# A two-layer decoder step on eight cores: 24 slab projection, gathered values of group 2, a ring of six weight buffers, eight resident masks

## The diff under test

- Startup: `con` chunks come first; the first gate Z is computed chunk by chunk with C and H; the two gates of the first chunk are taken in halves of k. The squares of x for the first norm are no longer made on the transposed tokens and summed by matmuls with ones: 15 tiles of x in rows (a new input) are loaded, and ScalarE and VectorE each square and sum them in one instruction per tile.
- For channel blocks 1 to 7, two chunks share the walk over a slab.
- The output projection takes its two last chunks in one pass (24 slabs), and the values of group 0 for the two first chunks (2 slabs) are computed behind it, ahead of gate and queries. The norms of the last chunk are computed during the queries. Queries are split without their norm; its factor is applied to the gates and to the table of the rotation.
- Weights: a ring of six buffers in place of three; `w_lo` is written in place of `w_raw`, and a load waits for the products of slab i - 6.
- Attention: 8 masks stay resident (before: 16 loads in a ring of four); group 2's scores are four matmuls per entry, one for each 32 rows, so that masking is one instruction in place of five and a reduction; scores are made three entries ahead; group 2's values are summed once for four entries; VectorE gates from PSUM. VectorE's split of a weight slab stands ahead of the rotation for some key slabs.

```diff
-RAW, SPLIT = 3, 3
+RING, SPLIT = 6, 3
...
+PASSES = [(0,), (1,), (2, 3)]
...
+        w_raw = [at(f"w_raw{b}", [P, KT, P], end + 4 * D * b) for b in range(RING)]
+        w_lo = [at(f"w_lo{b}", [P, KT, P], end + 4 * D * b, F32R) for b in range(RING)]
...
             def load_raw(i):
-                if i >= RAW:
-                    sp.wait_ge(s_wlo, i - RAW + 1)
+                if i >= RING:
+                    sp.wait_ge(s_acc, LAST_UNIT[i - RING] + 1)
...
+            def products(whats, slab, operands, ready=None, steps=None):
+                for k in range(KT):
+                    for out, (hi, lo, _) in zip(outs_of, operands):
+                        nc.tensor.matmul(out, w_hi[b][:, k, :], hi[:, k, :], start=(k == 0), stop=False)
+                    for out, (hi, lo, _) in zip(outs_of, operands):
+                        nc.tensor.matmul(out, w_hi[b][:, k, :], lo[:, k, :], start=False, stop=False)
+                    for out, (hi, lo, _) in zip(outs_of, operands):
+                        last = nc.tensor.matmul(out, w_lo[slab % RING][:, k, :], hi[:, k, :], start=False, stop=(k == KT - 1))
...
-                    for c in range(NU):
-                        one(GATE_C, c, U_CHUNKS, "C")
-                        if c > 0:
-                            x_spread(c - 1)
-                        one(GATE_H, c, U_CHUNKS, "H")
-                        x_sum(c)
+                    first_chunk()
+                    one(GATE_Z, 0, H_CHUNKS, "Z")
+                    for c in range(1, NU):
+                        one(GATE_C, c, U_CHUNKS, "C", {3: lambda: x_spread(1)}.get(c))
+                        one(GATE_H, c, U_CHUNKS, "H", {3: lambda: x_spread(2), 4: lambda: x_spread(3)}.get(c))
+                        if c < NCON:
+                            one(GATE_Z, c, H_CHUNKS, "Z", {2: lambda: x_spread(0)}.get(c))
...
+            for n in range(KT - 1):
+                out_a_pair(n, during_pair.get(n))
+            out_a(2, KT - 1, None, 0)
+            out_a(3, KT - 1, lambda: after_sum(2), 6)
...
+            for n in range(KVH):
+                for c in range(NCON - 1):
+                    pe.wait_ge(s_hnlo, KT * (c + 1))
+                    kv(("v", 0, n, c), SLAB_VE + n,
...
-                nc.tensor.matmul(b[:, 0:SUB], q_rows[:, 2, n, j, :], k_t2[:, n, 0:SUB], start=True, stop=True).then_inc(s_score, 1)
+                by_class = k_t2[:, n, 0:SUB].rearrange("p (b c q) -> p c b q", c=RES, q=BLOCK // RES)
+                for c in range(RES):
+                    rows = slice(BLOCK * c, BLOCK * (c + 1))
+                    last = nc.tensor.matmul(b[rows, :], q_rows[:, 2, n, j, rows], by_class[:, c], start=True, stop=True)
...
                 for c in range(RES):
-                    cols = slice(BLOCK * c, BLOCK * (c + 1))
-                    last = nc.tensor.matmul(out[:, cols], v_rows[:, VTILE[2, c], mine],
-                                            probs_t[b][:, 4 * P + BLOCK * c:4 * P + BLOCK * (c + 1)], start=False,
-                                            stop=(c == RES - 1))
+                    rows = slice(BLOCK * c, BLOCK * (c + 1))
+                    last = nc.tensor.matmul(bank_of[:, :].rearrange("p (j r) -> p j r", j=BATCH)[:, :, rows],
+                                            v_rows[:, VTILE[2, c], mine], class_t[x % 2][:, :, rows], start=False,
+                                            stop=(c == RES - 1), skip_group_check=True)
...
+            def row_squares(t):
+                x = rows[t % ROWS][0:m, :]
+                nc.scalar.activation(x, x, ACT.Square, accum_out=ssq[0:m, t:t + 1]).then_inc(s_ssq[0], 1)
...
-            for i in range(SLAB_V[1] + RAW + 3, SLAB_O + RAW + 1):
+            for i in range(SLAB_V[1] + RING, SLAB_O + RING - 2):
                 load_raw(i)
-            for m in range(MASK_RING, len(MASK_OF)):
-                load_mask(m)
-            for i in range(SLAB_O + RAW + 1, SLAB_O + RAW + 3):
-                load_raw(i)
```

More of the change, by code:

```diff
@@ L91 @@
 SPARE = PREFIX
+OUT_R = 520
 Y_AT = [("rest", SPARE, SPARE + CHUNK)] + H_CHUNKS[1:]
@@ L162 @@
 NORM_END = NU + 2 * NH
+ROWS = 5
+ROW_TILES = [(c, x, min(P, last - first - P * x)) for c, (_, first, last) in enumerate(U_CHUNKS) for x in range(3)]
 STEPS = 4
@@ L574, in _, with product @@
         def _(pe):
-            def product(what, slab, hi, lo, n, ready, between=None):
+            def product(what, slab, hi, lo, n, ready, between=None, at_k=KT // 2):
                 u_n, b = UNIT[what], slab % SPLIT
@@ L583, in product @@
                 for k in range(KT):
-                    if k == KT // 2 and between is not None:
+                    if k == at_k and between is not None:
                         between()
@@ L604, in norm_spread @@
                 pe.wait_ge(s_newton, STEPS * (i + 1))
+                if i < NU:
+                    if i >= 2:
+                        pe.wait_ge(*norm_used(i - 2))
+                    for x in range(3):
+                        m = ROW_TILES[3 * i + x][2]
+                        last = nc.tensor.matmul(rstd(i)[:, P * x:P * x + m], roots[0:m, i % 2, 0, x:x + 1].to_broadcast([m, P]),
+                                                ident[0:m, 0:m], start=True, stop=True)
+                    last.then_inc(s_spread, 1)
+                    return
                 for x, first in enumerate(norm_starts(n)):
@@ new lines, in together @@
+                def together(g, chunks, name):
+                    for first in range(0, len(chunks), 2):
+                        some = range(first, min(first + 2, len(chunks)))
+                        products([(name, f, c) for c in some], 4 * f + g,
+                                 [(tok_hi[chunks[c][0]][:, :, chunks[c][1]:chunks[c][2]],
+                                   tok_lo[chunks[c][0]][:, :, chunks[c][1]:chunks[c][2]],
+                                   chunks[c][2] - chunks[c][1]) for c in some])
@@ new lines, in first_chunk @@
+            def first_chunk():
+                part, first, last = U_CHUNKS[0]
+                for ks in (range(0, KT // 2), range(KT // 2, KT)):
+                    for g in (GATE_C, GATE_H):
+                        if ks[0] == 0:
+                            pe.wait_ge(s_wlo, g + 1)
+                        for k in ks:
+                            if g == GATE_C:
+                                pe.wait_ge(s_xlo, k + 1)
+                            out = bank(("CH"[g], 0, 0))[:, 0:last - first]
+                            hi, lo = tok_hi[part][:, k, first:last], tok_lo[part][:, k, first:last]
+                            nc.tensor.matmul(out, w_hi[g][:, k, :], hi, start=(k == 0), stop=False)
+                            nc.tensor.matmul(out, w_hi[g][:, k, :], lo, start=False, stop=False)
+                            done = nc.tensor.matmul(out, w_lo[g][:, k, :], hi, start=False, stop=(k == KT - 1))
+                        if ks[-1] == KT - 1:
+                            done.then_inc(s_acc, 1)
@@ new lines, in _, with kv @@
+            out_a(2, KT - 1, None, 0)
+            out_a(3, KT - 1, lambda: after_sum(2), 6)
+            def kv(what, slab, between=None, at_k=KT // 2):
+                part, first, last, _ = span(what)
+                product(what, slab, tok_hi[part][:, :, first:last], tok_lo[part][:, :, first:last], last - first, always,
+                        between, at_k)
+            for n in range(KVH):
+                for c in range(NCON - 1):
+                    pe.wait_ge(s_hnlo, KT * (c + 1))
+                    kv(("v", 0, n, c), SLAB_VE + n,
+                       {(0, 0): lambda: after_spread(2), (KVH - 1, NCON - 2): lambda: before_sum(2)}.get((n, c)),
+                       2 if n == 0 else 6)
@@ L691, in _ @@
+            during_queries = {2: lambda: after_sum(3), 5: lambda: after_spread(3), 17: lambda: before_sum(3),
+                              20: lambda: before_spread(3)}
             for p in range(PAIRS):
                 for x in range(2):
-                    product(("q", p, x), SLAB_Q + 2 * p + x, rest_hi[:, :, queries], rest_lo[:, :, queries], QS, always)
-            def kv(what, slab):
-                part, first, last, _ = span(what)
-                product(what, slab, tok_hi[part][:, :, first:last], tok_lo[part][:, :, first:last], last - first, always)
@@ L839, in _ @@
                 prepare(x)
+            scores(2)
             for e in range(NE):
@@ L872, in x_hi @@
                 part, first, last = U_CHUNKS[c]
-                x, n = tok_raw[part][:, k, first:last], (KT - 1) * c + k
+                x = tok_raw[part][:, k, first:last]
                 act.wait_ge(s_x0[k // 2] if c == 0 else s_x[c], 16)
@@ new lines, in _ @@
+            for n in range(KT):
+                if n == 7:
+                    root_before(0)
+                hi(SLAB_B + KT + n + 2)
+                if n == 0:
+                    root_after(0)
+                for x in {2: range(0, 2), 3: range(2, 5), 4: range(5, KT)}.get(n, ()):
```

(154 more changed lines are left out.)

955 lines of the change are left out of this document (545 added, 410 removed).

## The computation

```python
def conv_layer(x, past, g_pre, w_in, w_conv, w_out, g_post):
    T = x.shape[1]
    h = rms_norm(x, g_pre)
    b_gate, c_gate, u_in, z = jnp.split(h @ w_in, 4, axis=-1)
    u = c_gate * u_in
    up = jnp.concatenate([past.astype(u.dtype), u], axis=1)
    y = b_gate * causal_short_conv(up, w_conv, T)
    out = (y * jax.nn.silu(z)) @ w_out
    return x + rms_norm(out, g_post), up[:, -(CONV_W - 1):]
...
        q, z = b_queries(rms_norm(hp, b_norm_pre[j]), b_w_in[j], pos_p)
        res = [band_attn_prompt(q[:, :, g], k_p[:, :, g], v_p[:, :, g], WINDOWS[g], DILATIONS[g])
               for g in range(N_GROUPS)]
        hp = hp + rms_norm(merge_groups(res, z, b_w_out[j]), b_norm_post[j])
```

## Where the time went without the edit

| | us |
|---|---|
| median of 3 runs (lowest to highest) | 1090.61 (1090.05 to 1093.83) |
| span of the profiled execution, slowest of 8 cores | 1089.6 (1079.2 to 1089.6) |
| TensorE busy | 1018.4 (93%) |
| VectorE busy | 484.9 (45%) |
| ScalarE busy | 349.8 (32%) |
| GpSimd busy | 294.5 (27%) |
| TensorE busy between 80 and 550 us | 470.0 of 470.0 |
| share of the end chain: TensorE / VectorE / DMA / ScalarE | 69 / 10 / 6 / 5% |

### Profiler output for the unedited kernel

How to read it: one execution, slowest core, us unless ns; L and a number is a source line. 1 busy time by engine, 2 the same in 40 slices (tenths; PEclk the granted TensorE clock), 3 DMA queues, 4 the chain that set the end, 5 groups by cost and what they waited for, 6 DMA issues and landing times.

```text
span 1089.6 us, 16030 instructions; the slowest of 8 cores (1079.2 to 1089.6 us)
## 1 busy us (share of the span) xinstructions
PE 1018.4 (93%) x6440; PEld 989.8 (91%) x6440; DVE 484.9 (45%) x944; ACT 349.8 (32%) x629; POOL 294.5 (27%) x294
## 2 busy tenths in 40 slices
PE   4889999999999999999999799987899999989993
PEld 3879999999999999999999799987799999977783
DVE  6864032040320403203113657878876650566733
ACT  6732111021111211112012555555653321245542
POOL 5643212132121220311212003624745330200101
PEclk9999999999999999999999999988999999999996
DMA  8303106021030220211305844335267845852152
GB/s 257 117 20 88 46 20 143 1 78 47 20 89 16 56 68 20 58 46 39 85 1 128 248 133 158 98 135 189 97 198 215 214 126 184 274 177 65 38 91 84
DMA packets 49498, 113.40 MB, mean 104 GB/s; under 512 B 5744, under 2 KB 30448, under 8 KB 48624
## 3 DMA queue, kind: packets, MB, share of 16 engines
q1 hardware_dynamic: 45024, 101.90, 31.6%
q10 hardware_dynamic: 4400, 10.47, 4.1%
HBM read 98.32 MB, written 18.61 MB: 107 GB/s over the span
## 4 chain that ended last, share of the span: by engine, by line
PE 69%; DVE 10%; DMA 6%; ACT 5%; issue 4%; POOL 2%; SPq 1%; DVEq 0%; ACTq 0%; POOLq 0%
PE acc L587 21%; PE acc L589 21%; PE acc L588 21%; DVE w_lo L1215 3%; DMA scratch_q<-rot 2%; DMA w_raw<-slabs 2%; ACT w_hi L860 2%; DMA con_raw<-scratch_y 2%; DVE con_lo L1237 1%; PE mixed L823 1%; DVE total L1311 1%; PE acc L750 1%; PE mixed L826 1%; POOL con_lo L1647 1%; PE side L606 1%
## 5 line engine op out<-in xcount | busy, mean ns | idle before, releaser
L587 PE MATMUL acc<-con_hi,w_hi 128*128 128x384 f32 x992 | 336.0, 339 | 4.2 <-DVE con_lo L1237 4.2
L589 PE MATMUL acc<-con_hi,w_lo 128*128 128x384 f32 x992 | 333.3, 336 | 0.0
L588 PE MATMUL acc<-con_lo,w_hi 128*128 128x384 f32 x992 | 333.1, 336 | 0.0
L587 PE MATMUL acc<-rest_hi,w_hi 128*128 128x258 f32 (+5 forms) x864 | 266.2, 308 | 31.2 <-DVE rest_lo L1237 14.2
L589 PE MATMUL acc<-rest_hi,w_lo 128*128 128x258 f32 (+5 forms) x864 | 262.1, 303 | 0.0
L588 PE MATMUL acc<-rest_lo,w_hi 128*128 128x258 f32 (+5 forms) x864 | 261.7, 303 | 0.0
L587 PEld LDWEIGHTS acc<-rest_hi,w_hi 128*128 128x128 f32 x864 | 168.7, 195 | 36.9 <-issue 16.8
L587 PEld LDWEIGHTS acc<-con_hi,w_hi 128*128 128x128 f32 x992 | 187.8, 189 | 7.5 <-DVE con_lo L1237 7.3
L1215 DVE TENSOR_TENSOR w_lo<-w_raw,w_hi 128x1024 fp32r<-128x1024 f32 x116 | 155.4, 1346 | 74.1 <-ACT w_hi L860 73.8
L588 PEld LDWEIGHTS acc<-con_lo,w_hi 128*128 128x128 f32 x992 | 187.7, 189 | 0.0
L589 PEld LDWEIGHTS acc<-con_hi,w_lo 128*128 128x128 f32 x992 | 187.4, 189 | 0.0
(11 more groups left out here) (170 smaller groups left out, 1009.0 us busy)
## 6 DMA issues: line engine op xcount, KB each, us to landing
w_raw<-slabs SPq DMA_DIRECT2D x116, 512.0 KB, 4.9
mask<-masks SPq DMA_DIRECT2D x16, 320.0 KB, 2.9
con_raw<-x_t SPq DMA_DIRECT2D x3, 1536.0 KB, 20.9
x_sb<-x_t SPq DMA_DIRECT2D x3, 1536.0 KB, 10.0
out_moved<-cache ACTq DMA_DIRECT2D x8, 511.8 KB, 5.6
scratch_y<-conv SPq DMA_DIRECT2D x21, 192.0 KB, 4.9
scratch_q<-rot SPq DMA_DIRECT2D x48, 64.5 KB, 4.8
q_stage<-scratch_q SPq DMA_DIRECT2D x3, 1032.0 KB, 6.2
```

What stands on the lines that cost most here:

```text
L587: nc.tensor.matmul(out, w_hi[b][:, k, :], hi[:, k, :], start=(k == 0), stop=False)
L588: nc.tensor.matmul(out, w_hi[b][:, k, :], lo[:, k, :], start=False, stop=False)
L589: last = nc.tensor.matmul(out, w_lo[b][:, k, :], hi[:, k, :], start=False, stop=(k == KT - 1))
```

## On the chip

The edit saved 8.2% of the run time.

The changed kernel takes 1002.52 us (median of 4 runs), against 1090.59 us for the kernel before: a ratio of 0.918 with a 95% interval of 0.916 to 0.920, so 88 us less where 44 were forecast. The forecast's range ended at 1030. One of the four runs, 1095.81 us, fell in a slower state in which half of the chip shows a lower granted clock, and the ratio leaves it out; the other three took 1001.0 to 1003.2 us.

The account below looks back on a forecast made before the run. The prediction took TensorE to bound the kernel, busy for 1018 of 1090 us. Gains of 9 + 13 + 14 + 8 = 44 us gave 1046 us, 8 times in 10 between 1030 and 1066.

Parts of the forecast that it names:

- three of the four terms: The gains forecast for start, output projection with queries, attention and end: 9, 13, 14 and 8 us.
- Middle, forecast 13 us: Output projection and queries: early values fill TensorE's waits for norms, and the norms move into the queries; 13 us back.
- Start, forecast 9 us: Start of the kernel: lighter ScalarE, sooner splits, no column sums and a third gate, against 15 more row loads; 9 us back.
- the lighter ScalarE: Start: ScalarE no longer squares every transposed token chunk, so VectorE splits sooner; part of the 9 us.
- the third gate: Start: a third gate per chunk is multiplied while data arrives; part of the 9 us.
- Attention, forecast 14 us: Attention: 10 us from gathering group 2's small matmuls over four entries, 4 us from fewer bubbles between entries.
- The sum over four entries: Attention: group 2's 32-column matmuls, gathered over four entries, fall from 0.81 to about 0.2 us per entry; 10 us.
- forecast as 4: Attention: one masking pass instead of five, and scores three entries ahead, close some bubbles between entries; 4 us.
- End, forecast 8 us: End of the kernel, where the last weights land late: six ring buffers and stores placed elsewhere give back 8 us.
- the ring of six: End: six weight buffers, named together with moved stores for the 8 us.
- No gain from taking chunks in pairs in channel blocks 2 to 8: First projection, seven of eight channel blocks: TensorE has no gap and columns stay the same, so nothing expected from pairs.
- The feared loss: Short slabs: ring holds buffers, row loads delay chunks, TensorE waits and its clock falls; 1105 us, slower given 0.05.

## Review

### Why the prediction was too small

The forecast was 1046 us, 44 us under the kernel before; the kernel took 1002.5 us, 88 us under it. The direction and the list of places were right; three of the four terms were too small.

The main cause of the measured outcome is that TensorE hardly runs dry any more and hardly falls to a lower clock. That is worth 35 of the 88 us in the middle of the kernel (output projection to values), 19.6 in the start and 8 at the last projection. The attention gives 25 us, some 16 of them because its matmuls take less time and 9 because it waits less.

- Middle, forecast 13 us, measured 35.1. The step that failed: the forecast added the gaps of TensorE between 700 and 800 us (7.1 + 8.6) and took a little off. It left out the gaps from 600 to 700 and from 800 to 868 us, 9.3 us together, and it priced no time for the clock, though the profile showed a granted clock of 0.88 and 0.95 there. On the page's core the stages from 600 to 868 us had 25.1 us without work and lost some 13.4 us (an estimate) to a clock of 0.93 and 0.98; the changed kernel has 0.2 us and 1.00. The forecast also put the gaps on norms alone: of the 15.7 us between 700 and 800 us, 5.8 were waits for the low part of a weight slab. With the four early value products put back behind the queries, the stages took 16.0 us more: TensorE waited 14.6 us for the split of the queries' tokens, and the clock fell to 0.50 in the stall and just behind it. With eight slabs more to load and split, the output projection and the early values took 7.6 us more. Those two together are 24 of 35.1 us if they add; the other 11 may come from the moved norms, the new split of the queries and the ring, which no run took alone, and stay open.
- Start, forecast 9 us, measured 19.6. The forecast named the lighter ScalarE and the third gate, which is worth 6.7 us (measured by taking gate Z of the first block behind C and H of all chunks). The step that failed: it did not see that GpSimd's additions of squares made VectorE's token splits take 1.26 us in place of 0.61, although TensorE never waited for GpSimd there. With such additions put back on spare memory beside a late gate Z, the splits took 1.17 us and the start went from 95.8 to 110.0 us, which is about the start of the kernel before (108.7). The Trainium skill, page "SBUF — State Buffer", section "Who interferes with whom", says that a VectorE instruction with two SBUF inputs contends with a GpSimd instruction that reads SBUF; the splits have two such inputs, and by that rule, the trace agrees: 612 against 1174 ns.
- Attention, forecast 14 us, measured 25.2. The sum over four entries came as expected (0.89 us for four in place of 0.81 us each, some 9.4 us against 10). The step that failed is the scores of group 2, which the forecast put at nothing without a reason: as one matmul they took 0.86 us an entry, as four with 32 output rows each 0.37 us, and with all 128 rows in each of the four matmuls the attention took 6.4 us more. The remaining 9 us, forecast as 4, go with fewer waits between entries: TensorE's gaps fell from 6.6 to 1.1 us, the wait for the probabilities from 6.1 to 0.6 us, and the clock on the page's core rose from 0.98 to 1.00. This was read from the traces and not tested, and it leaves about 2 us without a place. The Trainium skill, page "TensorE: Matmul & The Clock Gate", section "Measured speedup vs the span model", has a measured speedup of 2.38 times for three matmuls of 32 output columns side by side, with 512 columns moving. Here four groups with 128 columns moving went 0.90 / 0.37 = 2.4 times as fast as four over all 128 output rows, and the entry as a whole gained 0.4 of the 0.53 us.
- End, forecast 8 us, measured 7.9. With only the last two weight loads moved ahead of the stores, the kernel before took 7.5 us less there. The forecast named the ring of six beside the order; the order alone does nearly all of it.
- No gain from taking chunks in pairs in channel blocks 2 to 8: right, 491.9 against 491.4 us.
- The feared loss, a ring that makes TensorE wait for weights (1105 us, for which the forecast gave no working), did not come: over 580 to 904 us the changed kernel has no wait for a slab. What it has there is one of 4.3 us for the loads of the caches.

### What to carry to other kernels

Where the bottleneck engine has gaps, price the whole stretch from the first gap to the last, and add the time that the lowered clock takes while it is "busy". Two readings from the window rows, length minus busy and (1 - clock) times length, gave 38 us here for stages that became 39 us shorter (median of the cores); the forecast had 13. Look at the mean time of one instruction on the engines that feed it: where an operation takes twice as long in one stage as in another, a neighbour may be slowing it, and the neighbour may be an engine that no wait of the bottleneck points to. Independent work placed where a norm must finish before the next product was worth about its own length here (16.0 us for 16.6 us of products). A queue's order of issue is the first thing to read when a transfer is late.

### What the runs showed of the hardware

- A VectorE operation with two inputs in SBUF, 128 x 384 float32, took 612 ns alone and 1174 ns on average (median 1359 ns) while GpSimd added 128 x 384 pairs in SBUF, which took 1235 ns each.
- Eight float32 matmul instructions of 128 columns took 0.37 us where they wrote four separate groups of 32 output partitions in turn, and 0.90 us where each wrote all 128.
- A stall of TensorE, 14.6 us in all, went with a granted clock of 0.50 from 720 to 735 us, over the second part of the stall and the first products behind it, and of 1.00 again behind 740 us. The kernel before ran its output projection, with no single wait over 3.6 us in that stage, at 0.93.
- Walking two chunks in turn over the same weights changed next to nothing: channel blocks 2 to 8 took 491.9 us chunk by chunk and 491.4 in pairs.
